# A decoder layer on eight cores: earlier loads of the sums of squares, own places for the third phase's norm tiles, norm tiles between a pass's middle w2 units, and w2's first half gated alone

**Profile.** How to read it: one execution, slowest core, us unless ns; L and a number is a source line. 1 busy time by engine, 2 the same in 40 slices (tenths; PEclk the granted TensorE clock), 3 DMA queues, 4 the chain that set the end, 5 groups by cost and what they waited for, 6 DMA issues and landing times.

```text
span 2924.8 us, 46842 instructions; the slowest of 8 cores (2891.7 to 2924.8 us)
## 1 busy us (share of the span) xinstructions
PE 2689.4 (92%) x14892; PEld 1262.3 (43%) x14892; DVE 1228.3 (42%) x1967; ACT 1316.4 (45%) x2196; POOL 594.3 (20%) x960
## 2 busy tenths in 40 slices
PE   5999999598999999998968899899999998999999
PEld 1344444244444544443423455454444443444444
DVE  2433312354454436464334545442655533444311
ACT  4555522245446457464223544554755522555400
POOL 0000044051160113442212404200333321000000
PEclk9999999799999999999989999999999999999999
DMA  7333289945846935767885364364344686211043
GB/s 198 73 79 80 69 234 253 266 113 141 200 129 149 224 87 147 191 155 196 273 248 155 100 179 129 108 169 118 105 144 149 175 263 218 80 37 44 19 148 125
DMA packets 214193, 436.59 MB, mean 149 GB/s; under 512 B 52576, under 2 KB 78432, under 8 KB 211808
## 3 DMA queue, kind: packets, MB, share of 16 engines
q1 hardware_dynamic: 204512, 380.10, 41.6%
q0 software_dynamic: 9440, 53.48, 12.3%
HBM read 402.05 MB, written 102.24 MB: 172 GB/s over the span
## 4 chain that ended last, share of the span: by engine, by line
PE 71%; DMA 12%; issue 4%; ACT 4%; DVE 4%; SPq 3%; POOL 1%; DVEq 0%; ACTq 0%; POOLq 0%
PE psf L700 26%; PE psf L709 12%; DMA x<-xr 7%; PE pso L700 5%; PE psS L700 5%; PE pso L790 3%; PE psS L750 2%; PE pso L709 2%; PE pso L764 2%; PE psS L709 2%; PE psS L790 2%; ACT region L861 2%; PE psS L734 2%; DMA xh<-x 2%; ACT fe L861 2%
## 5 line engine op out<-in xcount | busy, mean ns | idle before, releaser
L700 PE MATMUL psf<-region,w13s 128*128 128x512 bf16 x4232 | 1000.6, 387 | 36.7 <-DVE region L1080 28.1
L700 PEld LDWEIGHTS psf<-region,w13s 128*128 128x128 bf16 x4232 | 408.8, 99 | 536.0 <-issue 88.0
L709 PE MATMUL psf<-region,w2s 128*128 128x512 bf16 x2112 | 490.1, 386 | 35.6 <-DVE region L1049 14.6
L861 ACT ACTIVATE fe<-fe 128x512 f32<-128x512 f32 x704 | 442.2, 628 | 55.0 <-ACT fe L861 1.1
L861 ACT ACTIVATE region<-psS 128x1024 bf16<-128x1024 f32 (+3 forms) x267 | 217.6, 815 | 254.9 <-PE psS L750 165.2
L709 PEld LDWEIGHTS psf<-region,w2s 128*128 128x128 bf16 x2112 | 203.3, 99 | 291.8 <-issue 68.6
L861 ACT ACTIVATE fe<-psf 128x512 f32<-128x512 f32 x265 | 157.6, 595 | 340.7 <-PE psf L700 331.0
L1045 DVE TENSOR_TENSOR fu<-psf,fe 128x512 f32<-128x512 f32 x265 | 182.0, 687 | 248.3 <-ACT fe L861 247.7
L1056 DVE SCALAR_TENSOR_TENSOR xr<-psf,xr 128x512 f32<-128x512 f32 x96 | 66.4, 691 | 327.7 <-PE psf L709 282.9
L1049 DVE TENSOR_TENSOR region<-psf,fu 128x512 bf16<-128x512 f32 x264 | 182.7, 692 | 48.5 <-PE psf L700 22.0
L1205 POOL TENSOR_TENSOR acc<-acc,sq 128x512 f32<-128x512 f32 x96 | 114.4, 1192 | 430.4 <-ACT sq L861 430.1
(11 more groups left out here) (128 smaller groups left out, 2730.7 us busy)
## 6 DMA issues: line engine op xcount, KB each, us to landing
w13s<-w13bh SPq DMA_DIRECT2D x110, 512.0 KB, 3.4
xr<-x SPq DMA_DIRECT2D x192, 256.0 KB, 4.9
w13s<-w13ah SPq DMA_DIRECT2D x88, 512.0 KB, 4.7
xh<-x SPq DMA_DIRECT2D x160, 256.0 KB, 5.2
x<-xr SPq DMA_DIRECT2D x128, 256.0 KB, 5.4
w2s<-w2bh SPq DMA_DIRECT2D x80, 352.0 KB, 4.3
w2s<-w2ah SPq DMA_DIRECT2D x64, 352.0 KB, 6.0
region<-vd SPq DMA_DIRECT2D x24, 768.0 KB, 9.3
```

The lines of the kernel that those rows point to most:

```text
L700: ins = e.matmul(psf[b], lhsT=w13s[n % 4][:, 0 if k == "fa" else 1, kc, :], rhs=rhs, start=(kc == 0), stop=(kc == 7))
L709: ins = e.matmul(psf[b], lhsT=w2s[n % 2][:, c, :], rhs=rhs, start=(c == 0), stop=(c == NFC - 1))
L861: e.activation(out=out, in_=in_, func=func, **kw).then_inc(*done)
```

**Starting point.**

- time, median of 3 runs: 2912.49 us (2911.69 to 2920.06)
- the profiled execution: 2926.39 us, span of its slowest core 2924.8 us
- spans of the 8 cores: 2891.7 to 2924.8 us
- mean granted clock, slowest core: 0.968
- PE busy: 2689.4 us, 92%
- DVE / ACT / POOL busy: 1228.3 (42%) / 1316.4 (45%) / 594.3 us (20%)
- DMA: 436.59 MB, mean 149 GB/s
- chain that ended last: PE 71%, DMA 12%, issue 4%, ACT 4%, DVE 4%

**Task.**

```python
def reference(x, ...):                      # x: (16, 2048, 1024) float32, D_FF = 2816
    x = x + 0.5 * _swiglu(_rms_norm(x, ffn1_norm), ffn1_w1, ffn1_w3, ffn1_w2)
    h = _rms_norm(x, mix_norm)
    aq, ak, av, hq, hf, hi, hg = split(h @ w_in)         # 3584 columns
    attn_out = _dilated_attention(rope(_rms_norm(aq)), rope(_rms_norm(ak)), av)
    rec = _rms_norm(_hgrn2(hq, hf, hi, lower_bounds)) * silu(hg)
    x = x + concat(attn_out, rec) @ w_out
    x = x + 0.5 * _swiglu(_rms_norm(x, ffn2_norm), ffn2_w1, ffn2_w3, ffn2_w2)
    return x

def _swiglu(h, w1, w3, w2):
    return (silu(h @ w1) * (h @ w3)) @ w2
def _rms_norm(x, w):
    return x * rsqrt(mean(x * x, axis=-1) + 1e-6) * w
```

**Modification.** Five edits, all in the list of units, its loads and its waits; no arithmetic changes.

- The load of a block's sums of squares (`Ls`) may stand up to 60 units ahead of its matmul instead of 20, never ahead of its store.
- The norm tiles of the second mixer (`("m", 1, b)`) leave the rotating `XH` buffers and get 8 places of their own, `xn`, in the first 16 KB of the region. Those of block 0 are loaded (`Ly`) during the first sequence's last output projection block, those of block b when block b-1's tile in that place has been used.
- Three FFN units stand between the start of the second mixer and its first norm.
- In a pass, the next norm's 8 tiles stand after w2 row groups 1 to 6 (two each after 1 and 2), instead of one after each of the 8.
- A `wa` unit waits for gate tile 10, the last that it reads, and `wb` for tile 21 as before.

```diff
-                f.append(("nh", key, d))
+                f += [("nh", key, kc) for kc in ((), (0, 1), (2, 3), (4,), (5,), (6,), (7,), ())[d]]
...
-    m += [(("vo", seq), 0), (("gap",), W_LEAD if seq == 0 else 0)]
+    m += [(("vo", seq), 0), (("gap",), W_LEAD if seq == 0 else 3)]
...
-    uses = [... if x[0] == "xs" or (x[0] == "nh" and x[1][0:2] not in (("x", 0), ("m", 0)))]
+    uses = [... if x[0] == "xs" or (x[0] == "nh" and x[1][0:2] != ("x", 0) and x[1][0] != "m")]
...
+    early = next(i for i, x in enumerate(u) if x[0:4] == ("wo", 0, 3, 0))
     for b in range(4):
         for kc in range(8):
+            at = early + 3 * kc if b == 0 else last[(("m", 1, b - 1), kc)]
+            at = max(at, stored[("x1", 1, b, kc)] + 1)
+            assert at < last[(("m", 1, b), kc)]
+            put(at, ("Ly", b, kc))
...
-        at = max(i - 20, sst[key] + 1, nbs[n - 3][0] if n >= 3 else 0)
+        at = max(i - 60, sst[key] + 1, nbs[n - 3][0] if n >= 3 else 0)
...
+        xn = carve(0, [128, 8, 512], F32, 16384)
...
-                    w.wait_ge(*at("gT", (ph, NFC - 1, blk)))
+                    w.wait_ge(*at("gT", (ph, 10 if k == "wa" else NFC - 1, blk)))
...
+                    elif key[0] == "m":
+                        src = xn[:, kc, :]
+                        w.wait_ge(*at("xp%d" % kc, ("y", key[2], kc)))
...
+                elif k == "Ly":
+                    _, b, kc = x
+                    if b == 0:
+                        w.wait_ge(*at("sr0", (0, 14)))
+                        w.wait_ge(*at("sr1", (0, 15)))
+                        w.wait_ge(*at("pe", ("rt", 0, 15)))
+                    else:
+                        w.wait_ge(*at("nh", (("m", 1, b - 1), kc)))
+                    src = ("x1", 1, b, kc)
+                    w.wait_ge(*at("st%d" % tilest[src], src))
+                    e.dma_start(out=xn[:, kc, :], in_=tile_of("x1", src[1:])).then_inc(*mark("xp%d" % kc, ("y", b, kc), 16))
```

More of the change, by code:

```diff
@@ L286, in schedule @@
         put(stored[tile], ("Sr", n, tile))
-    uses = [(i, x) for i, x in enumerate(u) if x[0] == "xs" or (x[0] == "nh" and x[1][0:2] not in (("x", 0), ("m", 0)))]
+    uses = [(i, x) for i, x in enumerate(u) if x[0] == "xs" or (x[0] == "nh" and x[1][0:2] != ("x", 0) and x[1][0] != "m")]
     for n, (i, x) in enumerate(uses):
@@ L549, in program @@
                 useR[x] = len(useR)
-            if k == "xs" or (k == "nh" and x[1][0:2] not in (("x", 0), ("m", 0))):
+            if k == "xs" or (k == "nh" and x[1][0:2] != ("x", 0) and x[1][0] != "m"):
                 useH[x] = len(useH)
```

**Outcome.** Change in run time: -1.3%.

The change takes the kernel from 2912.49 to 2876.41 us (2875.23 to 2877.19, 3 runs), ratio 0.9868 with a 95% interval of 0.9842 to 0.9894: 36 us less between the medians. The profiled executions stand further apart, 2924.8 against 2875.6 us on their slowest cores and 2909.9 against 2861.8 on the mean of the eight.

A forecast was written before the change was run, and what follows sets the result against it. The prediction took TensorE to bound the kernel, busy 92% of the span, with the change acting on its idle time. Its terms, 12 + 24 + 5 + 9 + 4 - 6 = 48 us, gave 2864 us, between 2842 and 2892.

The forecast's parts named there:

- the pass ends: Ends of the FFN passes: 9 us from w2's first half no longer waiting, 4 us from norm tiles finished earlier.
- the charge: Set against the gains, 6 us: 2 MB of loads moved into crowded DMA, and sums loads holding the one queue.
- First mixer: Start of the first mixer: sums of squares loaded earlier, V then bound by its weights; 8 + 4, 12 us gained.
- the second wait: First mixer, second of two waits for the sums of squares load: 4 us counted as gained.
- Second mixer: Start of the second mixer: own places filled ahead and three FFN units end waits; 24 of 31 us gained.
- 5 of clock: Second mixer, matmuls after the stall: a slow clock that followed idleness; 5 us estimated back.
- The lead: Before the second mixer's first norm: three FFN units cover that norm, within the 24 of 31 us.
- Gate on w2's first half: Pass ends: wait for the last gate tile, 14.6 us, goes; second half comes 2.4 us later; about 9 us gained.
- Norm tiles ahead of the pass's end: Pass ends: norm tiles finished one unit before a pass ends give 4 us.
- The other way for the time: Every pass: queue held by early sums loads delays weights and residual tiles, some 60 us more, 2925 us; slower 0.03.

**Why the prediction of 2864 us came near, with parts that were off both ways.**

**The main cause.** The measured gain has three sources. The largest is at the ends of the FFN passes: w2's first half no longer waits for the last gate tile, and the next block's norm tiles are finished before the pass ends. With these two edits the passes took 23.7 us less on the mean core (13.3 with the gate alone, 9.7 with the spread norm tiles alone), and TensorE's wait for the last gate tile fell from 14.1 to 0.3 us. The second is the start of the second mixer, where the wait of the V projection's units for norm tiles, 20.6 us on the mean core, went away when those tiles had places of their own: 64.4 us with the whole change, 83.9 without places and lead (60.2 with the places and no lead). The third is the sums load, 4 us at the first mixer. Against them stands the w2 stage ahead of the second mixer, where w2 of the fourth FFN pass is multiplied: 76 us in the kernel before and in the three with the gate, the spread or the sums load alone, and 84 with the whole change.

**Time.** 2864 us was forecast, in 2842 to 2892; 2876.4 was measured, 36 us less than before instead of 48. Between single profiled executions the fall was 48 us on the mean core, but that of the kernel before reads long; with the unchanged stages averaged over several kernels the parts come to 4 + 20 + 24 + 2 - 8 = 42 us (2 us being the difference of kernels with both pass edits at the second mixer's start). The rest, to 36, is within what executions differ by. That the total came near is in part luck, since the errors offset: of the 48 us, the first mixer was 8 too high and the second 7, the pass ends were 11 too low (13 for 24), and the charge 2.

**First mixer, 12 us forecast, 4 measured.** The forecast was that the load of block 1's sums of squares, issued earlier, ends TensorE's wait for it, and that the V projection's weights bind next. The mechanism was right: once the sums load stood ahead of the norm tiles, the first V unit waited for the 1 MB load of its weights, 13.2 us in the slowest core's trace. The size was off. The forecast took the slowest core's 29.5 us wait as the price; the mean core waited 24.4 us, and the mean cores of three other kernels with the old load 21.5 to 22.2. And it counted the second wait, 4 us, as gained; instead V waited for norm tiles at the next blocks, 5.4 us on the mean core, which the longer wait had hidden. So some 22 us of waiting became 12.1 for the weights and 5.4 for norm tiles. By the Trainium skill, in "DMA: Bandwidth & Descriptors", section "Issuing engines are not separate DMA queues", transfers started by SyncE and by GpSimd run on the same 16 DMA engines and interleave. The trace agrees that the weights' own issuer doesn't spare them: issued at 525.99 us on GpSimd among SyncE's tile loads, they took 14.4 us to landing, and V started at 540.60; the same load for the second sequence, issued at 1341.0 us, took 11.5.

**Second mixer, 24 us of waits and 5 of clock forecast, 22 measured in all.** The stage fell from 86 us (the mean of four kernels without places and lead) to 64.4. V's waits went as told. TensorE's idle time in the stage fell by 21 us, from 29.1 to 7.9 on the mean core, and not by 24, because the w1/w3 units still wait for the other sequence's last norm tile, 6.00 us in place of 7.97: in the trace VectorE writes that tile at 1486.08 us, right behind an addition at 1485.47, and such additions wait for their residual tiles (up to 5.5 us before one, between 1447 and 1486 us of the slowest core). A new wait for VectorE's `fu` tile, 2.6 us, stands behind it. The clock came back as forecast, but not where the forecast looked. The 24 matmuls after that wait took 7.83 us, from 8.09; the V units behind them came down, the first 16 matmuls from 5.92 to 4.45 us and those of the next blocks from 5.30 to 3.62. In the stage TensorE worked 7.4 us at the low clock, from 17.8, which is worth 5.2 us. What the sum left out is the lead: it puts 5.3 us of work into this stage.

**The lead**, three FFN units between the second mixer's start and its first norm, was forecast as cover for the next norm, and its 5.3 us of matmuls as free. Without it the kernel was not slower: ratio to before 0.98 (0.9713 to 0.9886) against 0.9868 with it, stages 2188.7 against 2192.6 us. V waited 4.73 us once, but the three units worked elsewhere. With them the rest of the kernel, which they had left, was less than 1 us shorter (1173.1 against 1173.8).

**Gate on w2's first half, 9 us forecast, 13 measured.** The forecast let 2.4 us of each wait pass to the second half. In the trace the waits were 14.6 us in seven, 2.1 us each on average, so the 2.4 us of the first half cover 11.9 of the 14.6 (only the longest wait, 5.1 us, is more). This was to be read from the count and the longest in the same row.

**Norm tiles ahead of the pass's end, 4 us forecast, 10 measured.** The 4 us had no row behind them. On the mean core w1/w3 units waited 40.0 us for norm tiles before and 31.2 with the tiles spread, 8.8 us less.

**The charge, 6 us forecast, 8 measured, and for one reason too few.** The forecast blamed the 2 MB of loads for the own places. With places and lead alone the w2 stage of pass 4 took 79.3 us, and 80.0 without them but with the other edits: from 76, some 3 or 4 us each. Most of it is waiting for w2's weights. In this stretch of the slowest cores TensorE waited, before and after,

```profile
PE psf L709 <- DMA w2s<-w2ah: 6.3, 4, 2.5
```

```profile
PE psf L715 <- DMA w2s<-w2ah: 14.3, 4, 5.5
```

and on the mean core 7.2 and 12.6 us; the work at the low clock in the stage grew from 6.9 to 9.6 us. By windows, that stage before and after (columns: TensorE, weight loads, VectorE, ScalarE, GpSimd; then granted clock, DMA share, GB/s):

```profile
1416.00:1490.00 74.00, 67.70 (x305) 29.74 (x305) 20.11 (x28) 14.24 (x23) 21.75 (x20) 0.98 0.80 255
```

```profile
1395.00:1481.00 86.00, 71.41 (x300) 30.50 (x304) 22.12 (x32) 15.79 (x26) 23.83 (x21) 0.93 0.84 253
```

On these two cores the rate is the same, so the bytes grew with the time. Over all cores the stage moved 19.1 MB in 77.0 us before (249 GB/s) and 22.4 MB in 84.3 after (266), so the extra 3.3 MB, 12 to 13 us at these rates, came with 7 us. That the loads of w2 come late because DMA has more to move is an inference from this; it was not tried with fewer bytes. The gate, the spread and the sums load, each alone, did not lengthen it (76.7, 75.1 and 75.4), but the three together did; which pair does it was not run, and why stays open. The other way for the time, a queue held at every pass by sums loads that wait for their store, did not appear: with the sums load alone passes 1 to 3 took 802.2 us, as in kernels with the old load.

**What to carry to other kernels.**

Read the size of a wait on the mean core, not on the slowest one, and ask what waits just behind it: here some 22 us of waiting for the load of the sums were worth 4, because the V projection then waited 12 us for its weights and 5 us for norm tiles. For waits of a few microseconds that recur, the count and the longest in the row say how far a consumer split in two will cover them. Filler units are a fixed stock: units moved ahead of one wait can be missing at another, so price the move over the whole kernel. Here the three units cost 5.3 us where they went, and less than 1 us came back where they had been.

**What the runs showed of the hardware.**

The clock stayed low after waits that had shrunk but not gone: after 6.00 us of idleness 24 matmuls of 512 columns took 7.83 us, against 5.3 at the full clock, much as after 7.97 us (8.09). The next 15 ran at full clock (3.62 us); after a further wait of 2.61 us, 8 took 2.43 and the 16 of the first V unit 4.45, and the rows behind them are at full clock (8 in 1.89, 15 in 3.62). Over the whole kernel, TensorE was busy under the half clock (1.2 GHz) for 114.8 us before and 107.5 us after on the mean core: with 43.5 us less of waiting, only 7 us less of slow work. Most of that is a shift: at the second mixer's start the slow work fell from 20.0 to 7.4 us, while in passes 1 to 3 it rose from 31.2 to 36.9 and in the w2 stage of pass 4 from 6.9 to 9.6.

In the w2 stage ahead of the second mixer the DMA engines were busy for a share of 0.78 to 0.84 and moved 249 to 266 GB/s on the mean core, over all eight kernels.
